# Transposing softmax weights with SyncE's DMA queue instead of with TensorE

**Trace summary.** The page is one execution under the profiler, slowest core; times in us unless marked ns, Lnnn a source line. Parts: engine busy times, 40 slices in busy tenths (PEclk is TensorE's granted clock), DMA queues, the critical chain, the costliest instruction groups (busy, mean ns, idle before and its releaser), DMA issues.

```text
span 1259.7 us, 26394 instructions; the slowest of 8 cores (1253.1 to 1259.7 us)
## 1 busy us (share of the span) xinstructions
PE 1181.9 (94%) x8264; PEld 666.4 (53%) x8381; DVE 677.7 (54%) x1376; ACT 630.7 (50%) x1560; POOL 314.3 (25%) x529
## 2 busy tenths in 40 slices
PE   1689999999999999999999999999999899999997
PEld 1344444444444444479864555455555455555886
DVE  1235555452376566644455666554247666666436
ACT  3326566566157545554155556656615755555004
POOL 2006655554000010000105555555400000000000
PEclk9999999999999999999999999999999999999999
DMA  9954855743424779636399332444342544443323
GB/s 174 204 114 63 131 93 93 139 68 62 73 34 81 119 147 193 103 80 160 61 228 249 53 65 38 91 82 64 57 68 34 101 84 69 68 68 62 68 54 151
DMA packets 37946, 124.28 MB, mean 99 GB/s; under 512 B 4914, under 2 KB 7986, under 8 KB 37748
## 3 DMA queue, kind: packets, MB, share of 16 engines
q0 software_dynamic: 28176, 89.36, 43.0%
q1 hardware_dynamic: 9636, 33.23, 8.5%
HBM read 200.90 MB, written 14.95 MB: 171 GB/s over the span
## 4 chain that ended last, share of the span: by engine, by line
PE 84%; DMA 5%; ACT 4%; DVE 3%; issue 3%; POOL 1%; DVEq 0%; ACTq 0%; POOLq 0%
PE ps L619 57%; PE ps L1049 13%; PE ps L696 5%; DMA ring<-wadaT_t 2%; DMA ring<-wv_t 2%; PE ps L794 2%; PE ps L934 1%; ACT xn L1183 1%; DMA ring<-wcv_t 1%; PE ps L725 1%; PE ps L763 1%; ACT hT L1109 1%; PE ps L639 1%; DVE smx L1526 1%; DVE sn L1522 1%
## 5 line engine op out<-in xcount | busy, mean ns | idle before, releaser
L619 PE MATMUL ps<-hT,ring 128*128 128x512 bf16 (+1 forms) x3090 | 622.5, 356 | 15.5 <-DVE hT L1381 3.3
L619 PEld LDWEIGHTS ps<-hT,ring 128*128 128x128 bf16 x3168 | 286.0, 98 | 323.7 <-issue 18.7
L1183 ACT ACTIVATE xn<-sn,smx,att_sb 128x193 bf16<-128x193 f32 (+1 forms) x272 | 145.1, 537 | 62.3 <-DVE smx L1529 61.2
L1049 PE MATMUL ps<-ring,arena 128*128 128x256 bf16 x1496 | 165.6, 273 | 1.2 <-DVE arena L1719 0.8
L1049 PEld LDWEIGHTS ps<-ring,arena 128*128 128x128 bf16 x1496 | 145.7, 98 | 19.0 <-issue 2.4
L1833 POOL TENSOR_SCALAR tmp<-xn,smx 128x192 bf16<-128x192 bf16 (+1 forms) x184 | 135.7, 750 | 4.7 <-DVE smx L1536 4.6
L619 PE MATMUL ps<-arena,ring 128*128 128x512 bf16 (+1 forms) x628 | 124.0, 347 | 2.3 <-DVE arena L1617 1.4
L1084 ACT ACTIVATE sn<-x 128x1024 bf16<-128x1024 f32 x40 | 42.2, 1054 | 160.9 <-DVE x L1452 138.9
L1269 ACT ACTIVATE uext<-ps 128x512 bf16<-128x512 f32 x88 | 52.7, 599 | 132.6 <-PE ps L619 130.9
L1854 POOL DMA_DIRECT2D ring<-wup_t x44 | 23.4, 532 | 302.7 <-PE ps L619 292.7
L1707 DVE SCALAR_TENSOR_TENSOR C_sb<-uext,vecB_sb,C_sb 128x512 f32<-128x512 bf16 x88 | 66.1, 751 | 60.1 <-ACT C_sb L1280 56.2
(11 more groups left out here) (148 smaller groups left out, 1185.9 us busy)
## 6 DMA issues: line engine op xcount, KB each, us to landing
ring<-wup_t POOLq DMA_DIRECT2D x44, 512.0 KB, 7.4
ring<-wcv_t POOLq DMA_DIRECT2D x32, 384.0 KB, 6.4
ring<-wadaT_t POOLq DMA_DIRECT2D x16, 512.0 KB, 10.5
x<-xin SPq DMA_DIRECT2D x16, 512.0 KB, 12.9
ring<-wg_t POOLq DMA_DIRECT2D x16, 512.0 KB, 8.1
y<-x SPq DMA_DIRECT2D x16, 512.0 KB, 3.7
ring<-wdn_t POOLq DMA_DIRECT2D x16, 448.0 KB, 6.7
xl<-xin SPq DMA_DIRECT2D x10, 512.0 KB, 4.8
```

The source lines that it names most:

```text
L619: ins = e.matmul(ps[:, b, 0:n], lhsT=lhs(kc), rhs=rhs(kc), start=(kc == 0), stop=(kc == 7))
L1049: ins = e.matmul(ps[:, b, 0:QW], lhsT=AR[:, jf, tt * 128:(tt + 1) * 128], rhs=wv[:, jf - a, :], start=(jf == 0), stop=(jf == NJF - 1))
L1183: ins = e.activation(out=ex[slot][:, i, 0:hi], in_=sn[slot][:, i, 0:hi], func=AF.Exp, scale=scale, bias=smx[:, slot, 3, i:i + 1], accum_ou ...
```

**Old kernel.**

| what | value |
|---|---|
| time, median of 3 runs | 1263.45 us (1262.45 to 1348.01) |
| time of the profiled execution | 1261.27 us |
| its span on the slowest core | 1259.7 us |
| spans of the 8 cores | 1253.1 to 1259.7 us |
| TensorE busy | 1181.9 us (94%) |
| VectorE busy | 677.7 us (54%) |
| ScalarE busy | 630.7 us (50%) |
| GpSimd busy | 314.3 us (25%) |
| share of 16 DMA engines, GpSimd's queue | 43.0% |
| share of 16 DMA engines, SyncE's queue | 8.5% |
| TensorE's share of the chain that ended last | 84% |

**Computes.**

```python
def _sink_attend(q, k, v, dist, valid, sinks):
    s = jnp.einsum('...qhgd,...khd->...hgqk', q, k).astype(jnp.float32) * (HEAD_DIM ** -0.5)
    s = s - _alibi_slopes()[:, :, None, None] * dist[..., None, None, :, :]
    s = jnp.where(valid[..., None, None, :, :], s, NEG_INF)
    sink = sinks.astype(jnp.float32)[:, :, None, None]
    m = jnp.maximum(jnp.max(s, axis=-1, keepdims=True), sink)
    p = jnp.exp(s - m)
    p = p / (jnp.sum(p, axis=-1, keepdims=True) + jnp.exp(sink - m))
    return jnp.einsum('...hgqk,...khd->...qhgd', p.astype(v.dtype), v)

def _layer(x, c, ...):
    mod = jax.nn.silu(c) @ w_ada + b_ada
    h = _rmsnorm(x, norm1_g) * (1.0 + sc1) + sh1
    proj = h @ w_in                        # b, c, xa, q, k, v, two gates
    ya = (b_gate * causal_conv(c_gate * xa)) @ w_conv_out
    o = attend(q, k, v, sinks)             # window of 128 keys, 16 heads, 4 KV heads
    yb = o @ w_attn_out
    x = x + g1 * ((jax.nn.sigmoid(ga) * ya + jax.nn.sigmoid(gb) * yb) @ w_mix_out)
    h2 = _rmsnorm(x, norm2_g) * (1.0 + sc2) + sh2
    a, val = jnp.split(h2 @ w_up, 2, axis=-1)
    x = x + g2 * ((jax.nn.gelu(causal_conv(a)) * val) @ w_down)
```

**Patch.** The transposes leave TensorE's list, and so do ScalarE's copies out of PSUM bank 5. SyncE issues one DMA transpose for each unit, from `P` straight into `PT` (for a sample unit into `PTs`), when GpSimd has divided it. The new key weights of the samples, `Pn`, are turned by one more DMA. Three semaphores, one for each `P` buffer, tell of a transpose's landing; the product with V waits for both of its units, and GpSimd waits for the transpose of unit g-3 before it writes unit g. SyncE's other transfers of the middle stages are placed between the transposes.

```diff
             if TLAG <= slot < len(units) + TLAG:
-                out.append(("T", units[slot - TLAG]))
...
-            def turn_weights(g):
-                e.wait_ge(S["pool_ps"], at("pool_ps", g))
-                take(5)
-                for b in range(6 if UNITS[g][0] == "p" else 4):
-                    ins = e.transpose(psb(5)[:, b * 128:(b + 1) * 128], P[g % 3][:, b * 128:(b + 1) * 128], ident_b[:])
-                ins.then_inc(S["pe_T"], tick("pe_T", g))
-                held[5] = [("act_PT", (g,))]
...
             def weighted(ci, g):
...
-                e.wait_ge(S["act_PT"], at("act_PT", g))
+                e.wait_ge(S["d_p%d" % ((g - 1) % 3)], at("d_p", g - 1))
+                e.wait_ge(S["d_p%d" % (g % 3)], at("d_p", g))
...
-            def keep_weights(g):
-
-                unit = UNITS[g]
-                e.wait_ge(S["pe_T"], at("pe_T", g))
...
-                if PAIR_NO[g] >= 2 and unit[3] == 0:
-                    e.wait_ge(S["pe_PV"], at("pe_PV", [x for x in PAIR_NO if PAIR_NO[x] == PAIR_NO[g] - 2][1]))
-                e.activation(out=PT[PAIR_NO[g] % 2][:, unit[3], :, :], in_=psb(5)[:, 0:768].rearrange("p (b r) -> p b r", b=6), func=AF.Copy).then_inc(
-                    S["act_PT"], tick("act_PT", g))
...
                 if g >= 3:
-                    e.wait_ge(S["pe_T"], at("pe_T", g - 3))
+                    e.wait_ge(S["d_p%d" % (g % 3)], at("d_p", g - 3))
...
+            def turn_weights(g):
+                unit = UNITS[g]
+                e.wait_ge(S["pool_ps"], at("pool_ps", g))
+                if unit[0] == "s":
+                    out, in_ = PTs[:, 4 * unit[1]:4 * unit[1] + 4, :], P[g % 3][:, 0:512]
+                else:
+                    if PAIR_NO[g] >= 2 and unit[3] == 0:
+                        e.wait_ge(S["pe_PV"], at("pe_PV", [x for x in PAIR_NO if PAIR_NO[x] == PAIR_NO[g] - 2][1]))
+                    out, in_ = PT[PAIR_NO[g] % 2][:, unit[3], :, :], P[g % 3]
+                e.dma_start_transpose(out=out, in_=in_).then_inc(S["d_p%d" % (g % 3)], 16)
+                tick("d_p%d" % (g % 3), by=16)
+                counts[("d_p", g)] = running["d_p%d" % (g % 3)]
+                if unit == ("s", 3):
+                    e.dma_start_transpose(out=PnT[:], in_=Pn[:]).then_inc(S["d_pn"], 16)
...
+            for item in order_mid(0):
+                if item[0] == "N":
+                    turn_weights(item[1])
+                    if after == "spill":
+                        spill(0)
+                        e.dma_start(out=fg[0:32, :], in_=gb_d[1, 0:32, :]).then_inc(S["d_bias2"], 16)
+                        after = "fetch"
+                    elif after == "fetch":
+                        fetch_p(0)
+                        after = None
```

More of the change, by code:

```diff
@@ L405 @@
         ["d_xl0", "d_xl1", "d_id", "d_c", "d_vecA", "d_vecB", "d_att", "d_stc", "d_stf", "d_Dk", "d_Ds", "d_fg", "d_bias1", "d_bias2",
-         "d_spill", "d_gate", "d_okc", "d_ovc", "d_vc", "d_kc", "d_ok", "d_ov", "d_oc", "d_of",
-         "pe_ada", "pe_tr", "pe_qk", "pe_kwin", "pe_v", "pe_S", "pe_T", "pe_PV", "pe_low", "pe_cC", "pe_cX", "pe_cB", "pe_cU",
+         "d_spill", "d_gate", "d_p0", "d_p1", "d_p2", "d_pn", "d_okc", "d_ovc", "d_vc", "d_kc", "d_ok", "d_ov", "d_oc", "d_of",
+         "pe_ada", "pe_tr", "pe_qk", "pe_kwin", "pe_v", "pe_S", "pe_PV", "pe_low", "pe_cC", "pe_cX", "pe_cB", "pe_cU",
          "pe_g1", "pe_gb", "pe_yb", "pe_mx", "pe_fa", "pe_fv", "pe_dn", "pe_sPV",
@@ L410 @@
          "act_th", "act_tb", "act_fe", "act_fa", "act_halo", "act_fst", "act_ge",
-         "dve_set", "dve_mod", "dve_xn", "dve_hT", "dve_hs", "dve_qk", "dve_v", "dve_M", "dve_nm", "dve_rc", "dve_PT", "act_PT", "pool_ps", "pool_sink",
+         "dve_set", "dve_mod", "dve_xn", "dve_hT", "dve_hs", "dve_qk", "dve_v", "dve_M", "dve_nm", "dve_rc", "pool_ps", "pool_sink",
          "dve_bd", "dve_dg", "dve_u", "dve_cst", "dve_cv", "dve_t1", "dve_t2", "dve_mg", "dve_mt", "dve_mx", "dve_fh", "dve_fc2", "dve_fc3",
@@ L515, in build @@
         Pn = sb("Pn", [128, 128], BF16)
-        PnT = sb("PnT", [128, 128], BF16)
+        PnT = sb("PnT", [128, 1, 128], BF16)
         t2s = [C_sb[i].bitcast(BF16)[:, 0:512] for i in range(2)]
@@ L836, in sample_weighted @@
                     e.wait_ge(S["dve_v"], at("dve_v", ci, vt - 1))
-                    e.wait_ge(S["act_PT"], at("act_PT", SAMPLE_LAST))
+                    for r in range(4):
+                        e.wait_ge(S["d_p%d" % ((SAMPLE_LAST - r) % 3)], at("d_p", SAMPLE_LAST - r))
                     e.wait_ge(S["d_vc"], 64)
@@ L865, in mid_stage @@
                         scores(ci, item[1])
[L866 to L869, removed]
                     elif kind_ == "PV":
@@ L1185, in exps @@
                 ins.then_inc(S["act_P"], tick("act_P", g))
-            def keep_weights(g):
-                unit = UNITS[g]
-                e.wait_ge(S["pe_T"], at("pe_T", g))
-                if unit[0] == "s":
-                    e.activation(out=PTs[:, 4 * unit[1]:4 * unit[1] + 4, :], in_=psb(5)[:, 0:512].rearrange("p (s r) -> p s r", s=4), func=AF.Copy).then_inc(
-                        S["act_PT"], tick("act_PT", g))
-                    return
-                if PAIR_NO[g] >= 2 and unit[3] == 0:
-                    e.wait_ge(S["pe_PV"], at("pe_PV", [x for x in PAIR_NO if PAIR_NO[x] == PAIR_NO[g] - 2][1]))
-                e.activation(out=PT[PAIR_NO[g] % 2][:, unit[3], :, :], in_=psb(5)[:, 0:768].rearrange("p (b r) -> p b r", b=6), func=AF.Copy).then_inc(
-                    S["act_PT"], tick("act_PT", g))
             def out_rows(ci, qb, c):
@@ L1220, in mid_stage @@
                         exps(ci, item[1])
-                    elif kind_ == "T":
-                        keep_weights(item[1])
                     elif kind_ == "PV":
@@ L1538, in spread_new @@
             def spread_new():
-                e.wait_ge(S["pe_T"], at("pe_T", "n"))
-                e.tensor_copy(out=PnT[:], in_=psb(5)[:, 0:128]).then_inc(S["dve_PT"], tick("dve_PT", "n"))
-                e.wait_ge(S["dve_PT"], at("dve_PT", "n"))
+                e.wait_ge(S["d_pn"], 16)
                 for hk in range(4):
-                    pn = PnT[:, hk * 32:(hk + 1) * 32].rearrange("p (m t) -> p m t", m=4)
+                    pn = PnT[:, 0, hk * 32:(hk + 1) * 32].rearrange("p (m t) -> p m t", m=4)
                     e.tensor_tensor(out=bd[hk].rearrange("p m (s t) -> p m s t", s=16), in0=pn.unsqueeze(2).to_broadcast([128, 4, 16, 8]),
@@ L1916, in sp_program @@
             e.dma_start(out=stf_sb, in_=stf_d).then_inc(S["d_stf"], 16)
-            spill(0)
-            e.dma_start(out=fg[0:32, :], in_=gb_d[1, 0:32, :]).then_inc(S["d_bias2"], 16)
-            fetch_p(0)
+            after = None
[8 more added lines that the diff above has]
+                        fetch_p(0)
+                        after = None
+                elif item == ("adaG", 1):
+                    after = "spill"
+            assert after is None
             e.wait_ge(S["pe_fa"], at("pe_fa", 0, 6, 0))
@@ L1946, in sp_program @@
                 e.dma_start(out=o_v_s[s, 120:128, :], in_=vstage[1][s * 8:(s + 1) * 8, :]).then_inc(S["d_ov"], 16)
[L1947 to L1950, removed]
+            after = []
+            for item in order_mid(1):
+                if item[0] == "N":
+                    turn_weights(item[1])
+                    if "x" in after:
+                        e.wait_ge(S["pe_sPV"], at("pe_sPV", 1))
+                        load_x(1, 8)
+                        after.remove("x")
+                    if "cst" in after:
+                        e.wait_ge(S["dve_cst"], at("dve_cst", 7, 2))
+                        e.dma_start(out=o_conv, in_=cst[:]).then_inc(S["d_oc"], 16)
+                        after.remove("cst")
+                elif item == ("sPV", 1):
+                    after.append("x")
+                elif item == ("sx", 7, 2):
+                    after.append("cst")
+            assert not after
             e.wait_ge(S["dve_mt"], at("dve_mt", 1, ntiles(1) - 1, 1))
```

**Forecast.** TensorE was taken to bound the middle stages. The full 28 us gain would end at 1235 us; with about 15 us given back to late weights, 1248 us was stated, range 1232 to 1325 us.

**After the run.** Run time stayed within half a per cent, up by 0.27%.

The changed kernel took 1267.07 us (median of 12 runs, 1265.0 to 1271.38) against 1264.41 us of the kernel before on the same chip. The ratio is 1.0027, 95% interval 1.0015 to 1.0039: some 3 us slower. The times of the kernels are medians over all runs, while every ratio leaves out the disturbed runs, in which one die's cores show a lower granted clock and the time is several per cent longer, so a ratio is the safer comparison.

What follows compares the result with a forecast made beforehand.

Steps and rivals of the forecast that it cites:

- TensorE bounds the middle stages, and ScalarE's copies beside it don't count: Middle stages: TensorE busy 19.83 of 20.00 us at the full granted clock; ScalarE's copies run beside it with time to spare.
- Leaving TensorE gives back 28 us: Middle stages: 0.43 us a unit from transposes to scores, 27.5 us for 64 prompt units, about 1 us for samples.
- A transpose has 16 us and lands in 3.7 to 12.9 us, so time enough: SyncE's queue, middle stages: some 16 us for a 192 KB transfer; plain 512 KB transfers land in 3.7 to 12.9 us.
- The transposes' small packets delay weights and give back about 15 us: DMA engines, middle stages: 256-byte pieces on engines busy 0.76 make weight loads late now and then, costing about 15 us.
- The strongest other side: a transpose takes longer than a slot, and the units queue up, 1327 us: SyncE's queue: 8 us against 6.56 us a unit adds 92 us, ending near 1327 us; slower by over 2%: 0.34.
- The sum of 28 - 15 us: Whole kernel: 28 us gained by leaving TensorE, less about 15 us given back to late weight loads; stated time 1248 us.

**Why the prediction was wrong.**

The measured outcome, 0.27% slower where a gain of over 1% was forecast, is a gain of 15.7 us turned over by a price of 19 us. The main cause of the turn is one stall. At the opening of chunk 1's middle stage SyncE's list held 4 MB of x rows and 34 small stores ahead of the first DMA transposes. On core 2 the first transpose was issued 14.6 us after its unit was divided and took 12.1 us to land. TensorE, which had lost no time there before, stood for 6.4 to 9.6 us on every core and ran at the lower clock, 1.2 GHz, behind it. With the rows and the stores moved out of the way no core waited for a turned block, and the kernel took 1262.0 us against the 1267.07 us of the changed kernel, in ratios 0.9991 against 1.0027. With the rows alone moved the 8.1 us lost between 680 and 700 us were gone from the trace, while the time (ratio 0.9999, 0.9964 to 1.0034) can't tell. With the stores alone moved nothing was won (1267.65 us). So the stall decides the sign, and not the whole miss: without it the kernel is level with the one before, and still 14 us over the kernel with the prompt transposes simply left out (1247.8 us).

Point by point:

- *TensorE bounds the middle stages, and ScalarE's copies beside it don't count.* Right in the main: ScalarE lost 49 us of work, and no gain beyond TensorE's own showed. But TensorE did not get all its time back. Once its transposes were left out it waited 2.5 us more for VectorE and 2.6 us more for weights.
- *Leaving TensorE gives back 28 us.* Mis-sized, the first step that failed. With the prompt transposes left out and nothing in their place the kernel gained 15.7 us. I took 0.43 us a unit, from the start of the transposes to the start of the scores; 0.09 us of it stays without them (644 ns against 309 ns between the same neighbours, so 335 ns, or 21.4 us in all). The rest is about what TensorE's waits grew by, 4.9 us, half of it for weights and half for VectorE. The Trainium skill, page "VectorE: DVE Perf Modes", section "The three transpose paths", has 390 ns for one 128x128 bf16 transpose on TensorE; as an estimate from it six would cost 2.3 us. The trace shows 217 to 219 ns for one, and only 335 ns for six in a row, as they overlap; the measurement decides.
- *A transpose has 16 us and lands in 3.7 to 12.9 us, so time enough.* Right in the middle of the stages (median 6.1 to 6.9 us) and wrong where chunk 1 opens, which is the step that turned the sign. The landing itself kept within the forecast there too (8.1 to 12.7 us); what the forecast lacked was the wait before the issue. I took the slack from one steady slot of chunk 0 and never looked at what SyncE's own list carries when chunk 1's first unit is ready: eight row tiles of 512 KB and 34 stores. The first block was divided at 664.2 us, its transpose was issued at 678.8 us and landed at 690.9 us, so it took 26.7 us where 16 had been allowed. Its landing ran beside loads of cached values on GpSimd's queue, which took 77.7% of the 16 DMA engines' time from 679 to 692 us; what they add was not tested.
- *The transposes' small packets delay weights and give back about 15 us.* The direction was right, and the size came near it for another reason. Against the kernel without prompt transposes the changed one is 19 us slower (ratios 1.0027 and 0.9876). By the median instruction about 4 us of it fall in chunk 0 and 14 us in chunk 1. In chunk 1 the mean wait for turned blocks is 8.1 us, that for weights grows by 2.2 us (1.3 to 3.5 us), and the clock is at 1.2 GHz for 11.9 us more, which costs at most half of that, 6.0 us. So late weights are the smaller part here, and that 15 us came near was luck. But they grow to 5.9 and 7.7 us once the opening stall is out of the way, against 1.3 us with no prompt transposes, and are then the largest wait that is left. That DMA transposes make weights late is shown by this; that the load on the engines does it is argued, since doubling the transposes of chunk 1 left the waits for weights where they were (5.7 us). The Trainium skill, page "DMA: Bandwidth & Descriptors", section "Rules for kernel authors", says that queues of different engines run on the same 16 DMA engines and interleave. This case agrees, weakly: by the median of the eight cores the convolution weights on GpSimd's queue took 7.5 us to land in chunk 0 with no prompt transposes and 8.4 us with them on SyncE's, and 5.9 and 6.3 us in chunk 1; on core 2 it was 8.2 and 9.6 us in chunk 0, and 7.0 and 6.1 us in chunk 1.
- *The strongest other side: a transpose takes longer than a slot, and the units queue up, 1327 us.* It didn't happen. Issue takes 1.2 us, and the median landing in chunk 0 is 6.3 to 7.0 us on the eight cores, about one slot of 6.56 us, but with more than one in flight. With chunk 1's transposes doubled the kernel lost only about 10 us, so the queue had room in the steady part.

The sum of 28 - 15 us was thus wrong in both terms: 16 us of gain and 19 us of cost. Nor does it give the 1248 us that I stated, but 1250 us; the 2 us between them have no ground. The cost in chunk 0, about 4 us by the median core, can be accounted for: against the kernel without prompt transposes TensorE waits 0.8 us more for weights and 1.1 us for turned blocks, and the clock is at 1.2 GHz for 3.9 us more (7.7 against 3.8 us), which costs at most 2 us. What stays open is what makes the weights late, and how much of the long landing at the opening of chunk 1 is due to the stores and the cached values.

**What to carry to other kernels.**

A queue that is idle on average can be full at the one moment that matters. Before work on the critical path is moved to a DMA queue, list what that queue holds at each opening of a stage, and move bulk loads that nobody needs yet behind it. A stall of TensorE can cost more than its length: after 9.1 us of standing the granted clock was at 1.2 GHz for 5.1 us of the work behind it. Price an instruction group on TensorE by the time between its neighbours with and without it, not from its own first start; and expect part of a gain to go to the next resource, here VectorE and weights that were only just in time.

**What the runs showed of the hardware.**

The tile view of PT in the changed kernel's trace (issue duration in ns, minimum, median, maximum):

```profile
L1876 SPq DMA_TRANSPOSE PT<-tmp x43: 1195/1197/4379, 98.6 to 904.1; - x43
...
DMA to landing us min/median/max: 2.5/6.6/21.4
```

A transpose of 128x768 bf16 keeps SyncE 1.2 us when nothing is in its way, about 2.7 times what one of the 8 KB stores does (6.99 us for 16, 0.44 us each). The issue itself can take far longer: 14.29 us for one that was issued at 672.5 us behind the rows, the last of which landed at 682.9 us (the run with the stores alone moved). Landing took 2.5 us with little else moving, and 12.1 us beside the last stores and the loads of cached values. They move in packets of 256 bytes (53,536 packets more for 69 transposes and 13.15 MB more, which is 246 bytes each by the mean, as small packets are among them). For all that their share of the engines' time is small: 8.8% of 16 engines over 1263.8 us is 1,779 engine-us, or 1.6 us a transpose with all 16 at work, well under the 6.6 us that it takes to land.
